# Reordering key norms, value shifts, low-rank products, masks and transposes in a hybrid mixer and expert kernel

### What does this kernel compute?

```python
# RWKV-7 group: k, v, r come shifted; kk is k normalised over each head of 64
pa = pa + (centred_shift(pa) - pa) * mu
w = exp(-W_DECAY_SCALE * sigmoid(w0 + tanh(wd) @ w_up))      # low-rank, two directions
a = sigmoid(a0 + ad @ a_up)                                   # low-rank, two directions
kk = k * k_k
kk = kk * rsqrt(sum(kk * kk, -1) + 1e-12)
S = S * w_t + (S @ -kk_t) (kk_t * a_t)^T + v_t k_t^T          # the scan, forward and backward
# latent attention, per head
p = softmax(q @ k^T * scale); o = p @ v
# retention, per head: layer norm of the output over 128, times silu(gate)
o = layer_norm(o, gn_g, gn_b) * silu(gt)
# both sub-layers
x = layer_norm(ALPHA * x + g1 * (concat(groups) @ w_out), ln1_g, ln1_b)
x = layer_norm(ALPHA * x + g2 * experts(x * (1 + sc2) + sh2), ln2_g, ln2_b)
```

### Which lines change?

Five parts. Ahead of the attention VectorE's shifts and key squares come before the rotation of the retention queries and keys, TensorE sums the squares after the fourth key product, ScalarE takes the roots there, the low-rank products of the first direction stand between the value products, and the v shifts follow the key norms. After retention the first masks' products come ahead of the low-rank products of the second direction, and the v transposes after both. The moments of the retention norm run in slots 0, 1, 2 and 4 of the first iteration of the recurrence, its end in slot 6 and its transposes in slot 7. The k transposes of a batch move from its own slot 0 to slot 9 of the iteration before. In the tail g2 is multiplied in at the eviction of the transposed rows, now on VectorE, the additions of the second half of the tokens stand between the steps of the first half's norm, and TensorE reads the count that decides on a further expert round earlier. The scratch for the retention norm gets another place.

```diff
@@ -271,8 +271,8 @@
         att = [cols(x0 + 1024 * h, TT, LAT) for h in range(C_HEADS)]
-        nt, oC = cols(wr0, LT, C_W), cols(wr0 + 1024, LT, C_W)
-        ntT = split(cols(wr0, LT * C_W), 4, LAT)
+        nt, oC = cols(x0 + 6656, LT, C_W), cols(wr0 + 1024, LT, C_W)
+        ntT = split(cols(x0 + 6656, LT * C_W), 4, LAT)
         rtmp2 = cols(gr0 + 2304, BANK)
@@ -331,6 +331,8 @@
         RET_S = (0, 1, 6, 7, 2, 3, 0, 1)
+        LORA = (2, 3, 6, 7)
+        NORM_SLOTS = (0, 1, 2, 4)
         block = ctx.enter_context(nc.Block())
@@ -364,10 +366,12 @@
         for it_ in range(NB):
-            add_item(it_, 0, it_, "k")
+            if it_ == 0:
+                add_item(0, 0, 0, "k")
             add_item(it_, 0, it_, "b")
             if it_ + 1 < NB:
                 add_batch(it_, it_ + 1)
+                add_item(it_, 9, it_ + 1, "k")
         for n_, kind_ in enumerate(("gate0", "gate1", "bonus1", "bonus0")):
@@ -660,17 +664,18 @@
                 nc.gpsimd.memset(v, 0.0)
-            pool.wait_ge(sem("lora"), 16)
-            nc.gpsimd.memset(zs[4], 0.0).then_inc(step("rw_zero")[0], 1)
             pool.wait_ge(sem("ret_o"), C_HEADS)
             pool.wait_ge(*step("folded"))
             identity(0)
+            pool.wait_ge(sem("lora"), 16)
+            nc.gpsimd.memset(zs[4], 0.0).then_inc(step("rw_zero")[0], 1)
             keys(1)
             identity(1)
-            pool.wait_ge(sem("ret_t_out"), LT)
-            L(nc.gpsimd.tensor_tensor(oCT, oCT, ntT, ALU.mult), "ret_done")
             for b in range(2, NB):
                 keys(b)
+                if b == 2:
+                    pool.wait_ge(sem("ret_t_out"), LT)
+                    L(nc.gpsimd.tensor_tensor(oCT, oCT, ntT, ALU.mult), "ret_done")
                 if b == 4:
@@ -746,34 +751,37 @@
                 nc.scalar.activation(qn[:, h, :], bank[h % 4][:, 0:LAT], ACT.Copy).then_inc(sem("qn_out"), 1)
+                if h == 3:
+                    act.wait_ge(*step("wad_shift"))
+                    nc.scalar.activation(wadt[sel_lo], wadt[sel_lo], ACT.Tanh).then_inc(step("wad_tanh")[0], 1)
+            nc.scalar.activation(oCT, gt, ACT.Sigmoid).then_inc(step("ret_gate")[0], 1)
+            act.wait_ge(*step("gd_shift"))
+            nc.scalar.activation(gsig[0:GD, :], gsig[0:GD, :], ACT.Sigmoid).then_inc(step("gd_sig")[0], 1)
             for h in range(B_HEADS):
                 act.wait_ge(sem("kn_mm"), h + 1)
                 nc.scalar.activation(kn[:, h, :], bank[h % 4][:, :], ACT.Copy).then_inc(sem("kn_out"), 1)
-            act.wait_ge(*step("wad_shift"))
-            nc.scalar.activation(wadt[sel_lo], wadt[sel_lo], ACT.Tanh).then_inc(step("wad_tanh")[0], 1)
...
+                if h == 3:
+                    for tt in range(TT):
+                        act.wait_ge(sem("kk_sum"), tt + 1)
+                        nc.scalar.activation(sqa[:, tt, :], bank[4 + tt][:, :], ACT.Sqrt, bias=eps[:, 2:3]).then_inc(
+                            sem("kk_root"), 1)
             def lora(n):
...
                 dst = (siga if a else sigw)[d][:, :, c, :]
-                nc.scalar.activation(dst, split(bank[n % 4 if d else 4 + n % 4][:, :], 4, P), ACT.Sigmoid,
+                nc.scalar.activation(dst, split(bank[LORA[n % 4] if d else 4 + n % 4][:, :], 4, P), ACT.Sigmoid,
                                      bias=vec[:, bias:bias + 1]).then_inc(sem("lora_out"), 1)
-            for n in range(8):
-                lora(n)
             for n in range(2 * TT):
+                if n in (2, 4):
+                    for i in range(2 * n - 4, 2 * n):
+                        lora(i)
                 act.wait_ge(sem("v_mm"), n + 1)
                 nc.scalar.activation(vB[:, n // 2, BANK * (n % 2):BANK * (n % 2 + 1)], bank[n % 4][:, :],
                                      ACT.Copy).then_inc(sem("v_out"), 1)
-            for tt in range(TT):
-                act.wait_ge(sem("kk_sum"), tt + 1)
-                nc.scalar.activation(sqa[:, tt, :], bank[4 + tt][:, :], ACT.Sqrt, bias=eps[:, 2:3]).then_inc(
-                    sem("kk_root"), 1)
             def turned_out(g, o):
@@ -846,10 +854,6 @@
                                      ACT.Copy).then_inc(sem("v_t_out"), 1)
-            act.wait_ge(sem("variance"), 1)
-            st = split(stat[:, 0:24], 3, 8)
-            nc.scalar.activation(st[:, 2, :], st[:, 1, :], ACT.Sqrt, bias=eps[:, 0:1], scale=1.0 / C_VD).then_inc(
-                sem("norm_root"), 1)
@@ -896,6 +900,10 @@
                 if it == 0:
+                    act.wait_ge(sem("variance"), 1)
+                    st = split(stat[:, 0:24], 3, 8)
+                    nc.scalar.activation(st[:, 2, :], st[:, 1, :], ACT.Sqrt, bias=eps[:, 0:1], scale=1.0 / C_VD).then_inc(
+                        sem("norm_root"), 1)
                     for q in range(LT):
@@ -903,7 +911,7 @@
                         last.then_inc(sem("ret_t_out"), 1)
-                for slot in range(4, 8):
+                for slot in range(4, 10):
                     for n in slots.get((it, slot), ()):
@@ -980,11 +988,6 @@
                 act.wait_ge(sem("window"), ROUNDS * N_EXPERTS + 1)
-            for c in range(4):
-                for s in range(ST):
-                    act.wait_ge(sem("yt_t"), ST * c + s + 1)
-                    nc.scalar.activation(yt[:, s, BANK * c:BANK * (c + 1)], bank[s][:, :], ACT.Copy).then_inc(
-                        sem("yt_out"), 1)
             for tt in range(LT):
@@ -1092,16 +1095,6 @@
-            rtv = rtmp2.rearrange("p (a b) -> p a b", a=2)
-            cos2, sin2 = bc(cosT, 2, 1), bc(sinT, 2, 1)
...
-            V(nc.vector.tensor_tensor(rk[:, :, CTX:TOK], rk[:, :, CTX:TOK], rtv, ALU.add), "ret_qk")
             shift(wadt.rearrange("p s (u e) -> p s u e", u=2), wp, 12, signal="wad_shift")
@@ -1115,6 +1108,16 @@
             V(nc.vector.tensor_tensor(sqa, flat, flat, ALU.mult), "kk_sq")
+            rtv = rtmp2.rearrange("p (a b) -> p a b", a=2)
+            cos2, sin2 = bc(cosT, 2, 1), bc(sinT, 2, 1)
...
+            V(nc.vector.tensor_tensor(rk[:, :, CTX:TOK], rk[:, :, CTX:TOK], rtv, ALU.add), "ret_qk")
             ka = vec[:, V_KA:V_KA + 4]
@@ -1133,6 +1136,8 @@
                 normalise(tt)
+            for c in range(4):
+                shift(tiles4(vs, c), vp[:, c], 8 + c, signal="v_shift")
             for g in range(B_HEADS):
@@ -1146,13 +1151,11 @@
                                               ALU.mult), "probs")
+                if g == 4:
+                    dve.wait_ge(sem("lora_out"), 8)
+                    cumulate(0)
                 if g < 4:
-                    shift(tiles4(vs, g), vp[:, g], 8 + g, signal="v_shift")
-                    if g == 3:
...
-                    c = g - 4
+                    c = g
                     shift(tiles4(rs, c), split(rp[:, c, :], 1, LAT + 2), c)
@@ -1165,13 +1168,17 @@
-            def norm_start(x, scratch, width, st):
...
-                V(nc.vector.tensor_reduce(st[:, 1, :], scratch, AX.X, ALU.add), "variance")
+            def norm_start(x, scratch, width, st, part=None):
+                if part in (None, 0):
+                    V(nc.vector.tensor_reduce(st[:, 0, :], x, AX.X, ALU.add))
+                    V(nc.vector.tensor_scalar(st[:, 0, :], st[:, 0, :], -1.0 / width, None, ALU.mult))
+                if part in (None, 1):
+                    V(nc.vector.tensor_tensor(x, x, bc(st[:, 0, :], width, 2), ALU.add))
+                if part in (None, 2):
+                    V(nc.vector.tensor_tensor(scratch, x, x, ALU.mult))
+                if part in (None, 3):
+                    V(nc.vector.tensor_reduce(st[:, 1, :], scratch, AX.X, ALU.add), "variance")
@@ -1277,19 +1284,20 @@
                 features(0, part)
-            dve.wait_ge(sem("ret_out"), C_HEADS)
-            norm_start(ret_x, ret_scratch, C_VD, ret_stat)
-            dve.wait_ge(sem("lora_out"), 16)
-            features(1, 0)
             for slot in (4, 6, 8):
                 for n in slots[-1, slot]:
                     item(n)
+            dve.wait_ge(sem("lora_out"), 16)
+            features(1, 0)
             dve.wait_ge(*step("rw_zero"))
...
                 m = 2 * (it - 1)
-                if it == 0 and slot == 1:
+                if it == 0 and slot in NORM_SLOTS:
+                    dve.wait_ge(sem("ret_out"), C_HEADS)
+                    norm_start(ret_x, ret_scratch, C_VD, ret_stat, NORM_SLOTS.index(slot))
+                if it == 0 and slot == 6:
                     dve.wait_ge(sem("norm_root"), 1)
@@ -1501,22 +1509,44 @@
                 expert(e)
+            dve.wait_ge(sem("window"), N_EXPERTS + 1)
             with dve.If(dve.value_load(starts[0:1, ROUNDS * N_EXPERTS:ROUNDS * N_EXPERTS + 1]) > WIN):
                 with dve.Fori(N_EXPERTS, ROUNDS * N_EXPERTS) as n:
                     expert(n)
+                dve.wait_ge(sem("window"), ROUNDS * N_EXPERTS + 1)
+            def scaled_rows(c):
+                cc = slice(BANK * c, BANK * (c + 1))
```

(152 more changed lines are left out.)

### What does the profiler show before the change?

The page is one execution under the profiler, slowest core; times in us unless marked ns, Lnnn a source line. Parts: engine busy times, 40 slices in busy tenths (PEclk is TensorE's granted clock), DMA queues, the critical chain, the costliest instruction groups (busy, mean ns, idle before and its releaser), DMA issues.

```text
span 1669.9 us, 47451 instructions
## 1 busy us (share of the span) xinstructions
PE 1541.5 (92%) x21652; PEld 1190.4 (71%) x21652; DVE 609.4 (36%) x943; ACT 255.1 (15%) x530; POOL 115.3 (7%) x180
## 2 busy tenths in 40 slices
PE   5989999999999688999989997698999999999986
PEld 2146446557864377999986443498999999999972
DVE  4745656652045675655633306300010010000005
ACT  2020000000014344121200003110001001000023
POOL 0002222220000001212100000000000000000000
PEclk9989999999998897999987998799999999999998
DMA  9989999994130010000021933169999999999921
GB/s 358 425 309 386 321 331 341 348 374 156 52 125 0 0 52 6 4 4 4 4 91 46 360 123 136 66 264 355 396 381 401 401 381 402 399 394 389 401 116 50
DMA packets 95978, 381.98 MB, mean 229 GB/s; under 512 B 12946, under 2 KB 45969, under 8 KB 66817
## 3 DMA queue, kind: packets, MB, share of 16 engines
q1 hardware_dynamic: 77266, 313.25, 48.1%
q0 software_dynamic: 18432, 67.12, 10.9%
q10 hardware_dynamic: 176, 0.05, 0.0%
HBM read 378.26 MB, written 2.13 MB: 228 GB/s over the span
## 4 chain that ended last, share of the span: by engine, by line
PE 83%; DVE 8%; DMA 4%; ACT 2%; issue 2%; SPq 0%; DVEq 0%; ACTq 0%
PE bank L2063 21%; PE bank L1573 18%; PE bank L1772 11%; PE bank L2094 10%; PE bank L1942 6%; PE bank L1576 3%; DMA arena<-in_mod_w_dram 3%; PE bank L2039 2%; PE bank L1542 2%; PE bank L1779 1%; PE bank L1675 1%; PE bank L1629 1%; PE bank L1649 1%; PE bank L2118 1%; DVE arena L1130 1%
## 5 line engine op out<-in xcount | busy, mean ns | idle before, releaser
L2063 PE MATMUL bank<-arena 128*64 128x96 f32 x8192 | 345.3, 245 | 4.1 <-DVE arena L1484 2.1
L2063 PEld LDWEIGHTS bank<-arena 128*64 128x64 f32 x8192 | 342.8, 136 | 5.0 <-issue 5.0
L1573 PE MATMUL bank<-arena 128*128 128x256 f32 (+2 forms) x928 | 298.3, 483 | 1.3 <-ACT arena L721 1.3
L1573 PEld LDWEIGHTS bank<-arena 128*128 128x128 f32 (+1 forms) x928 | 175.5, 189 | 123.2 <-issue 108.9
L1772 PE MATMUL bank<-arena 64*64 64x32 f32 (+2 forms) x5952 | 212.7, 234 | 21.4 <-DVE arena L1232 12.1
L1772 PEld LDWEIGHTS bank<-arena 64*64 64x64 f32 x5952 | 207.3, 149 | 32.4 <-DVE arena L1232 13.0
L1034 DVE SCALAR_TENSOR_TENSOR arena<-arena 128x1024 f32<-128x1024 f32 x128 | 163.8, 1285 | 105.2 <-DMA arena<-in_mod_w_dram 104.2
L1490 DVE TENSOR_TENSOR arena<-arena,bank 128x192 f32<-128x192 f32 x32 | 11.3, 354 | 461.9 <-ACT arena L965 461.9
L2094 PE MATMUL bank<-arena 128*64 128x96 f32 x4096 | 172.3, 246 | 2.4 <-issue 2.4
L2094 PEld LDWEIGHTS bank<-arena 128*64 128x64 f32 x4096 | 170.2, 137 | 2.8 <-issue 2.8
L1942 PE MATMUL bank<-arena 128*128 128x512 f32 x256 | 111.9, 595 | 0.0
(11 more groups left out here) (310 smaller groups left out, 1098.5 us busy)
## 6 DMA issues: line engine op xcount, KB each, us to landing
arena<-in_exp_w_dram SPq DMA_DIRECT2D x192, 1024.0 KB, 6.8
arena<-in_mod_w_dram POOLq DMA_DIRECT2D x128, 512.0 KB, 6.5
arena<-in_mod_w_dram SPq DMA_DIRECT2D x16, 2048.0 KB, 10.2
arena<-in_w_in_dram SPq DMA_DIRECT2D x15, 2048.0 KB, 16.7
arena<-in_w_out_dram SPq DMA_DIRECT2D x12, 768.0 KB, 6.8
arena<-parked_rows SPq DMA_DIRECT2D x1, 4096.0 KB, 15.7
arena<-in_w_out_dram SPq DMA_DIRECT2D x4, 1024.0 KB, 4.7
arena<-in_mla_w_uq_dram SPq DMA_DIRECT2D x1, 3072.0 KB, 9.8
```

What stands on the lines that cost most here:

```text
L1573: last = nc.tensor.matmul(bank[n % 8][0:w, 0:t1 - t0], wring[g % 3][:, k, j:j + w], xT[:, k, t0:t1], start=(k == 0), stop=(k == KT - 1))
L2063: last = nc.tensor.matmul(bank[2 * (f // 2) + w][q, (f % 2) * WIN:(f % 2 + 1) * WIN], ering[(2 * (k // 4) + w) % 6][:, k % 4, f * P:(f + 1 ...
```

### How fast was the old version?

| what | value |
| --- | --- |
| median of three executions | 1670.85 us (1664.21 to 1672.91) |
| the profiled execution | 1671.82 us, span 1669.9 us |
| mean granted TensorE clock | 0.949 of full |
| TensorE busy | 1541.5 us, 92% |
| VectorE busy | 609.4 us, 36% |
| ScalarE busy | 255.1 us, 15% |
| GpSimd busy | 115.3 us, 7% |
| chain that ended last | TensorE 83%, VectorE 8%, DMA 4%, ScalarE 2% |

### What did the forecast say?

The prediction took TensorE to bound the kernel, so that a microsecond counts only where TensorE waits. Its terms, 16 + 6 + 10 - 2 + 2 + 4.5 = 36.5 us, gave 1634 us, range 1625 to 1646.

### Faster or slower?

The edit saved 2.7% of the run time.

The changed kernel takes 1624.17 us (median of four, 1621.99 to 1625.25) against 1668.59 before: a ratio of 0.9732, 95% interval 0.9702 to 0.9763. The forecast was 1634 us with a lower bound of 1625, so the direction was right and the gain, 44.4 us against 36.5, lay just beyond the range.

What follows compares the result with a forecast made beforehand.

Steps and rivals of the forecast that it cites:

- The start of attention: Up to the first transposed probabilities: the 11.24 us wait, the 2.68 us wait and the slower start behind it go, 16 us gained.
- Attention groups: Inside attention: most of the other 5 us of waits for probabilities goes and the group period shortens a little, 6 us gained.
- The recurrence: TensorE's 12.1 us of waits in eight places for lower-triangle operands are covered by v and k transposes, 10 us gained.
- The moments between the levels: Retention moments inside the first levels of the recurrence delay VectorE and put 2 us back.
- The forecast's fear: Moments and norm parts stall the first iterations' levels, a lower clock eats the attention gain: near 1675 us; chance of slower 0.02.
- The tail: After the experts: 2 us from reading the register early, 4.5 us from folding g2 and moving one addition.
- Reading the register early: In the tail, saves 2 us of the 4.08 us issue gap behind the last expert.
- g2 folded in and the additions interleaved: In the tail, one 0.70 us operation leaves each of four pairs and one addition runs under ScalarE's squares: 4.5 us.

### Why the prediction fell short

**Main cause.** The change gains 44.4 us because it closes waits of TensorE, above all the one of 11.24 us at the start of attention (that part put back alone costs 21.5 us) and those at the seams of the recurrence, where one batch ends and the next begins (the k transposes put back alone cost 10.2), and because most of these waits were followed by a stretch at half the clock (1.2 instead of 2.4 GHz), which goes with them. In the pair of profiles, 47.0 us apart, TensorE's idle time falls by 34.2 us and its busy time for the same products by 12.8. The prediction priced waits by their idle time and allowed for the clock only at the start. That the second part is real was shown by adding work only: useless products in the seams of the old kernel, about as long as its waits there (1.05 us, and 2.12 in one), made it 15.7 us faster. From the first seam to the last the two profiles differ by 11.5 us, and the granted clock rises from 0.92 to 1.00.

**The start of attention: 16 us forecast, 19.4 in the profile.** The four key norms and the sums ahead of them did leave the path, and the 11.24 us wait for the first probabilities is gone. With this part put back alone the kernel took 1645.63 us, 21.5 more; in its profile the start is 19.0 us longer and the attention groups 5.1, and the recurrence happens to be 3.5 shorter. Of the 19.4 us 14.8 are idle time and 4.6 are clock, and the forecast counted too little for the clock: the sixteen low-rank instructions took 6.96 us behind a 2.68 us wait and take 3.98 now, and the value products 16.0 and now 14.5.

**Attention groups: 6 us forecast, 5.1 measured.** The number fits, but only in part by the mechanism. The forecast was that most of the 4.9 us of waits beside the long one go and that the period of a group shrinks a little. The waits fell to 2.1 us, a gain of 2.8; most of the other 2.3 us is clock that the 11.24 us wait had cost: right behind it the first eight transposing instructions took 2.06 us and the next four of the scores 2.83, and now they take 1.36 and 1.89. That these came out near the sum is partly luck.

**The recurrence: 10 us forecast for waits closed, less 2 for the moments (mean and variance of the retention norm) moved into its first levels; measured 5.5 ahead of the first level and 15.5 behind it.** This is the step that failed, and what carried the gain past the forecast range. The waits were read rightly: those for the lower-triangle operands went from 12.1 to 1.2 us as forecast. But the half clock behind them was put at nothing. Of the 21.0 us 11.9 are idle time and 9.1 are TensorE's busy time for the same products; a seam cost 1.5 us of clock or more beside its wait (26.08 us of TensorE for 769 instructions of one iteration before, 24.57 after). With only the k transposes put back the kernel took 1634.41 us, 10.2 more, with a scatter of 14 us. A part of the 15.5 us is luck of the clock in single iterations.

**The moments between the levels: a loss of 2 us forecast, 9.4 us measured** by putting them back (1614.75 us). They hardly cost VectorE's time: the recurrence starts as early with them ahead of it, and the wait that stands in its first iteration, 2.26 us long, was there before the change too (2.50 us). But now the clock stays at half for most of that iteration: 34.4 us at a granted clock of 0.61. With the moments left in place and the wait filled with useless products, that iteration took 26.2 us at 1.00 and the kernel 1601.17. Nor are the 9.4 us shown to be the price of the moments: in the kernels with the part ahead of the attention or with the k transposes put back, the moments and the 2.26 us wait stand as they do in the changed kernel, yet the first iteration took 29.2 and 28.5 us. What makes the half clock last so long in the one and not in the others was not found. The forecast's fear, a lower granted clock and stalled levels, was half right: the clock fell, the levels did not stall, and it was put as a way to lose everything and not as a term of the sum.

**The tail: 6.5 us forecast, 1.4 in the profiled pair.** Reading the register early took the gap behind the last expert from 4.08 to 3.62 us, 0.5 and not 2: most of it isn't the read. The chain that ended last (start, us, what) shows the rest:

```profile
1563.81 3.62 issue
...
1574.48 3.68 PE bank L2164 x16
1578.16 4.21 PE bank L2154 x8
...
1589.30 20.62 PE bank L2154 x48
1609.92 0.02 issue
1609.94 0.70 DVE arena L1530
```

With g2 folded in and the additions interleaved, VectorE is no longer what the second half waits for; TensorE's 48 summing instructions are, 20.62 us back to back, and from their start to the end of the span it is 33.6 us where it was 37.2, a gain of 3.6 where 4.5 was forecast. Against that, sixteen transposing instructions took 3.68 us at half clock where the profiled execution before had 1.97, and the first summing ones 4.21 instead of 3.44. That isn't the change's doing: the old tail shows 3.67 in the old kernel with useless products in the seams, and the new tail 1.97 in the kernel with the moments put back. Like with like, from the first transposed row to the end it is 56.4 us in the old tail and 53.2 in the new, 3.2 us.

**Left open.** Why some waits cost clock and others don't was not found: the changed kernel keeps a seam with a wait of 1.17 us, and the granted clock stays at 1.00 behind it. The end of the recurrence, 383 to 390 instructions, took 28 us at 0.52 in the profiles before and after, and 16 us at 0.98 to 1.00 in two of the experiments. In all of them it follows waits of 0.5 to 2.5 us that the profile puts down to issue. What decides was not found.

### What carries over to other kernels?

Where TensorE is the bound, price each of its waits as idle time plus the stretch at half clock that follows, if one does, and read that stretch from the granted clock in narrow windows, not from busy shares. Before moving work about, fill the wait with products of no use: what the kernel gains is what the clock costs there, and the filler itself may be the cheaper change. A wait that stays, however short, can cost more after a change than before it, so look at the clock behind every wait that is left.

### What did the runs show of the hardware?

A wait of 1.05 us was enough for the granted clock to fall to half. At the seam shown it fell about 1.5 us after work had resumed and stayed there for some 3 us; at the seam before that, at 678.19, it was at half at once and for some 6 us. But a wait of 1.17 us in the changed kernel, and one of 1.06 us with the k transposes put back, had a granted clock of 1.00 behind them. Behind a 2.26 us wait in the first iteration the clock stayed at half for some 25 us in the changed kernel, with TensorE busy throughout, and for some 6 to 8 us in the kernels with the k transposes or the part ahead of the attention put back. The same kernel differs from execution to execution: the one before ran from 1658.3 us at a mean granted clock of 0.958 to 1675.6 at 0.947. The Trainium skill, "TensorE: Matmul & The Clock Gate", Part 1, calls the count of slow products at a kernel's start "run-variable". These runs don't count them there, but over the whole kernel they scatter likewise: with only the k transposes put back, from 1626.3 us at 0.966 to 1640.3 at 0.953. With 36 useless products in one place the kernel of 1624 us took 23 us less, 8.2 of them in the iteration where they stand.
